# Expert weights in pairs: one transfer for a chunk's gate and up pieces, two rings of places for thirteen single ones

## The edit

The host lays gate and up of a chunk side by side (wgu, 16 KB for each partition) and the down pieces in a table of their own (wdown). A pair A, B is one transfer of 2 MB into a double place; a D piece is one of 1 MB into a single place. There are five double and three single places, still 13 MB. A double place is loaded again once its B has been used. The order of the queue is pair n, then the D that is used beside pair n-1; the four last D pieces are issued behind the last pair. The loop for overfull experts, which the data of this case do not enter, is adapted to the two tables.

```diff
+PAIR_PLACES, DOWN_PLACES = 5, 3
-LOADS = load_order()
-LOADED = {piece: n for n, piece in enumerate(LOADS)}
+def use_order():
+    order = []
+    for c in range(CHUNKS):
+        order.append(("h", c))
+        if c >= LAG:
+            order.append(("l", c - LAG))
+    return order + [("l", c) for c in range(CHUNKS - LAG, CHUNKS)]
+PAIR_USE = use_order()
+DOWN_USE = [(kind, c - 1) for kind, c in PAIR_USE if c]
+DOWN_USE.insert(len(DOWN_USE) - LAG, ("h", CHUNKS - 1))
+DOWN_USE.append(("l", CHUNKS - 1))
...
+        def landed(eng, kind, letter, c):
+            if letter == "D":
+                n = DOWN_TURN[kind, c]
+                eng.wait_ge(down_full[n % DOWN_PLACES], 16 * (n // DOWN_PLACES + 1))
+            else:
+                n = PAIR_TURN[kind, c]
+                eng.wait_ge(pair_full[n % PAIR_PLACES], 16 * (n // PAIR_PLACES + 1))
...
+            def load_pair(n, e):
+                to = pair_place(n, raw, more).rearrange("p b n -> p (b n)")
+                sp.dma_start(to, of_expert(wgu, e, PAIR_USE[n][1] % NC_E)).then_inc(pair_full[n % PAIR_PLACES], 16)
+            def load_down(n, e):
+                kind, c = DOWN_USE[n]
+                sp.dma_start(held(kind, "D", c), of_expert(wdown, e, c % NC_E)).then_inc(down_full[n % DOWN_PLACES], 16)
...
-            for n, (kind, letter, c) in enumerate(LOADS):
-                ...
-                if n >= SLOTS:
-                    was, its_letter, its_c = LOADS[n - SLOTS]
-                    ...
-                expert_load(n, expert[kind, k])
+            def ahead(d, n):
+                kind, c = DOWN_USE[d]
+                return c < CHUNKS - 1 and PAIR_TURN[kind, c + 1] <= n
...
+            load_pair(3, owner("l", 0))
+            downs = DOWN_PLACES
+            for n in range(PAIR_PLACES, len(PAIR_USE) + 2):
+                if n < len(PAIR_USE):
+                    was, its_c = PAIR_USE[n - PAIR_PLACES]
+                    used(was, "B", its_c)
+                    load_pair(n, owner(*PAIR_USE[n]))
+                last = len(DOWN_USE) if n > len(PAIR_USE) else n - 1
+                while downs < last and (n > len(PAIR_USE) or ahead(downs, n - 1)):
+                    was, its_c = DOWN_USE[downs - DOWN_PLACES]
+                    used(was, "D", its_c)
+                    load_down(downs, owner(*DOWN_USE[downs]))
+                    downs += 1
...
+    wgu = gu.transpose(0, 1, 3, 2, 4).reshape(NE * NC_E, P, 2 * PIECE)
+    wdown = dn.reshape(NE * NC_E, P, PIECE)
```

More of the change, by code:

```diff
@@ L160, in group, with encoder @@
     return [(kind, "A", c), (kind, "B", c)] + ([(kind, "D", c - 1)] if c else [])
-def load_order():
+def use_order():
     order = []
     for c in range(CHUNKS):
-        order += group("h", c)
+        order.append(("h", c))
         if c >= LAG:
[L169 to L173, removed]
-LOADS = load_order()
-LOADED = {piece: n for n, piece in enumerate(LOADS)}
-def encoder(nc, x, consts, rows, params, bmat, cmat, dmat, wmix, wglu, wrouter, wffn, tokens, out):
+            order.append(("l", c - LAG))
[4 more added lines that the diff above has]
+DOWN_USE.append(("l", CHUNKS - 1))
+PAIR_TURN = {use: n for n, use in enumerate(PAIR_USE)}
+DOWN_TURN = {use: n for n, use in enumerate(DOWN_USE)}
+def encoder(nc, x, consts, rows, params, bmat, cmat, dmat, wmix, wglu, wrouter, wffn, wgu, wdown, tokens, out):
     with ExitStack() as ctx:
@@ L309, in encoder @@
         mix_full = [sem(f"mix_full{i}") for i in range(2)]
-        raw_full = [sem(f"raw_full{i}") for i in range(SLOTS)]
+        raw_full = [sem(f"raw_full{i}") for i in range(RING)]
+        pair_full = [sem(f"pair_full{i}") for i in range(PAIR_PLACES)]
+        down_full = [sem(f"down_full{i}") for i in range(DOWN_PLACES)]
         block = ctx.enter_context(nc.Block())
@@ L351, in loads @@
                 if self.moe:
-                    turns = self.m * (3 * NC_E // RING) + turns + (-(-2 * PIECES // SLOTS) - HEAVY * (3 * NC_E // RING))
+                    turns = self.m * (3 * NC_E // RING) + turns - HEAVY * (3 * NC_E // RING)
                 return turns * 16 + (0 if self.slot(j) < SKIP else 16)
@@ L371, in walk, with pair_place, spot, held @@
                     step(j, 0, *order[j])
[L373 to L386, removed]
+        def pair_place(n, first, second):
+            k = 2 * (n % PAIR_PLACES)
+            return first[:, k:k + 2] if k < RING else second[:, k - RING:k - RING + 2]
+        def spot(kind, letter, c, first, second):
+            if letter == "D":
+                return second[:, 2 * PAIR_PLACES - RING + DOWN_TURN[kind, c] % DOWN_PLACES]
+            return pair_place(PAIR_TURN[kind, c], first, second)[:, 0 if letter == "A" else 1]
+        def held(kind, letter, c):
+            return spot(kind, letter, c, raw, more)
+        def low_half(letter, c):
+            return spot("h", letter, c, raw_low, more_low)
+        def landed(eng, kind, letter, c):
+            if letter == "D":
+                n = DOWN_TURN[kind, c]
[3 more added lines that the diff above has]
+                eng.wait_ge(pair_full[n % PAIR_PLACES], 16 * (n // PAIR_PLACES + 1))
         def columns(m):
@@ L468, in mixer @@
                 if l == DEPTH - 1:
-                    for n in (6, 7):
-                        expert_load(n, 0)
+                    load_pair(2, 0)
                     sp.wait_ge(s["cat_ready"], 2 * DEPTH)
-                    expert_load(10, 0)
+                    load_down(0, 0)
+                    load_pair(4, 0)
                     sp.wait_ge(s["unit_done"], unit(l, "out", 3) + 1)
-                    for n in (11, 12):
-                        expert_load(n, 0)
+                    load_down(1, 0)
+                    load_down(2, 0)
             def load(slot, index, free):
@@ L482, in load, with of_expert, used, load_again @@
                 sp.dma_start(raw[:, PLACE[slot]], src).then_inc(raw_full[slot], 16)
[L484 to L489, removed]
+            def of_expert(table, e, c):
+                at = e * NC_E + c
+                return table[at] if isinstance(at, int) else table[bass.ds(at, 1)].rearrange("a p n -> p (a n)")
+            def load_pair(n, e):
[4 more added lines that the diff above has]
+                sp.dma_start(held(kind, "D", c), of_expert(wdown, e, c % NC_E)).then_inc(down_full[n % DOWN_PLACES], 16)
+            def used(kind, letter, c):
+                if kind == "h":
+                    sp.wait_ge(s["piece_done"], BASE + count(letter, c) + 1)
+                else:
+                    sp.wait_ge(s["light_done"], count(letter, c) + 1)
+            def load_again(slot, src, free):
+                sp.wait_ge(s["lo_done"], free)
+                sp.dma_start(raw[:, PLACE[slot]], src).then_inc(raw_full[slot], 16)
             first = [((q + SKIP) % RING, q) for q in range(RING)]
@@ L499, in _, with owner @@
             base = 3 * NC_D
-            for j in range(RING):
-                if j not in LENT:
-                    load(j, base + j, base + j - RING + 1)
+            sp.wait_ge(s["lo_done"], base - 4)
+            load_pair(0, 0)
+            sp.wait_ge(s["lo_done"], base - 1)
+            load_pair(1, 0)
             sp.wait_ge(s["piece_done"], base)
-            mixer(1, [], [(j, base + j) for j in LENT])
+            mixer(1, [], [])
             sp.wait_ge(s["order_ready"], 1)
             expert = {("h", 0): 0}
-            for n, (kind, letter, c) in enumerate(LOADS):
-                if n < SLOTS and kind == "h":
-                    continue
+            def ahead(d, n):
+                kind, c = DOWN_USE[d]
+                return c < CHUNKS - 1 and PAIR_TURN[kind, c + 1] <= n
+            def owner(kind, c):
                 k = c // NC_E
@@ L514, in _ @@
                     expert[kind, k] = sp.value_load(order[0:1, e:e + 1], min_val=0, max_val=NE - 1)
-                if n >= SLOTS:
-                    was, its_letter, its_c = LOADS[n - SLOTS]
[L517 to L520, removed]
-                expert_load(n, expert[kind, k])
+                return expert[kind, k]
+            load_pair(3, owner("l", 0))
[11 more added lines that the diff above has]
+                    downs += 1
             sp.wait_ge(s["tables_ready"], 1)
@@ L531, in _, with again @@
                     n = sp.snap(m, min_val=HEAVY, max_val=2 * HEAVY)
-                    with sp.Fori(0, 3 * NC_E // RING) as g:
+                    def again(letter, c, p):
+                        src = of_expert(wdown if letter == "D" else wgu, e, c)
+                        if letter != "D":
+                            src = src[:, 0:PIECE] if letter == "A" else src[:, PIECE:2 * PIECE]
+                        return src, 3 * NC_E * n + (base - RING + 1) + p
+                    load_again(0, *again("A", 0, 0))
+                    load_again(1, *again("B", 0, 1))
+                    with sp.Fori(0, (NC_E - 2) // 2) as g:
                         for j in range(RING):
```

(36 more changed lines are left out.)

## The program it belongs to

```python
def moe_swiglu(h, w_router, b_router, w_gate, w_up, w_down):
    """Top-2-of-8 expert SwiGLU, softmax over the two selected router logits."""
    ...
    for e in range(N_EXPERTS):
        out = out + gates[:, e:e + 1] * swiglu(t, w_gate[e], w_up[e], w_down[e])

def swiglu(h, w_gate, w_up, w_down):
    return (jax.nn.silu(h @ w_gate) * (h @ w_up)) @ w_down
```

## The kernel as it stood

| what | before |
| --- | --- |
| time, median of 3 | 1450.02 us |
| time of the profiled execution | 1450.22 us |
| its span in the trace | 1448.4 us |
| TensorE (PE) busy | 1355.1 us, 94% |
| VectorE (DVE) busy | 874.6 us, 60% |
| ScalarE (ACT) busy | 702.6 us, 49% |
| moved by DMA | 435.60 MB, 66330 packets |
| chain that ended last | PE 62%, DMA 19%, DVE 10%, ACT 6% |
| median from issue to landing of a 1 MB piece into raw / more | 20.4 / 23.0 us |

### One profiled run, no edit

The page is one execution under the profiler, slowest core; times in us unless marked ns, Lnnn a source line. Parts: engine busy times, 40 slices in busy tenths (PEclk is TensorE's granted clock), DMA queues, the critical chain, the costliest instruction groups (busy, mean ns, idle before and its releaser), DMA issues.

```text
span 1448.4 us, 19211 instructions
## 1 busy us (share of the span) xinstructions
PE 1355.1 (94%) x7286; PEld 988.5 (68%) x7286; DVE 874.6 (60%) x1120; ACT 702.6 (49%) x1039; POOL 135.6 (9%) x111
## 2 busy tenths in 40 slices
PE   7997889999899779799999999999999999999996
PEld 6866558888787555676766676767676666676673
DVE  6888754544388875675554665465564555655543
ACT  4578444434346863344444454454544544544442
POOL 0455200000005640000000000000000000000000
PEclk9997999999899889899999999999999999999999
DMA  8541335444263123599999999999999999999994
GB/s 344 176 165 34 124 125 194 175 176 170 118 220 117 62 95 142 228 398 420 410 420 421 421 422 408 421 421 421 421 422 407 421 420 421 421 420 421 420 420 169
DMA packets 66330, 435.60 MB, mean 301 GB/s; under 512 B 8192, under 2 KB 14720, under 8 KB 16576
## 3 DMA queue, kind: packets, MB, share of 16 engines
q1 hardware_dynamic: 64848, 429.60, 73.6%
q0 software_dynamic: 1392, 4.78, 0.9%
HBM read 429.11 MB, written 2.10 MB: 298 GB/s over the span
## 4 chain that ended last, share of the span: by engine, by line
PE 62%; DMA 19%; DVE 10%; ACT 6%; issue 2%; SPq 1%; ACTq 0%; DVEq 0%
PE ps L2106 15%; DMA more<-wffn 11%; PE ps L2141 9%; PE ps L1994 7%; PE ps L2092 7%; DMA raw<-wffn 5%; PE ps L1973 4%; PE ps L2123 4%; PE ps L1761 4%; PE ps L1899 2%; PE ps L1876 2%; DMA cw<-cmat 2%; ACT uppers L712 1%; DVE raw_low L1288 1%; DVE raw L1241 1%
## 5 line engine op out<-in xcount | busy, mean ns | idle before, releaser
L1288 DVE TENSOR_TENSOR more_low<-more,uppers 128x2048 fp32r<-128x2048 f32 x89 | 203.0, 2291 | 111.5 <-ACT uppers L712 111.2
L1288 DVE TENSOR_TENSOR raw_low<-raw,uppers 128x2048 fp32r<-128x2048 f32 x79 | 180.2, 2290 | 93.5 <-ACT uppers L712 93.4
L712 ACT ACTIVATE uppers<-more 128x2048 fp32r<-128x2048 f32 x89 | 168.9, 1911 | 72.4 <-DMA more<-wffn 72.4
L2106 PE MATMUL ps<-uppers,xh 128*128 128x512 f32 x448 | 187.3, 418 | 10.5 <-DVE raw_low L1288 5.5
L712 ACT ACTIVATE uppers<-raw 128x2048 fp32r<-128x2048 f32 x79 | 149.9, 1910 | 66.5 <-DMA raw<-wffn 64.2
L2106 PE MATMUL ps<-uppers,xl 128*128 128x512 f32 x448 | 177.4, 396 | 0.0
L2106 PEld LDWEIGHTS ps<-uppers,xh 128*128 128x128 f32 x448 | 84.9, 190 | 70.0 <-DVE more_low L1288 18.6
L1994 PE MATMUL ps<-wsplit,xh 128*128 128x512 f32 (+1 forms) x352 | 112.5, 392 | 5.0 <-DVE hv L1314 3.4
L2141 PE MATMUL ps<-more,xlight 128*64 128x256 f32 x960 | 110.9, 383 | 0.0
L2141 PE MATMUL ps<-raw,xlight 128*64 128x256 f32 x832 | 96.2, 383 | 0.0
L2106 PEld LDWEIGHTS ps<-uppers,xl 128*128 128x128 f32 x448 | 85.4, 191 | 15.2
(11 more groups left out here) (317 smaller groups left out, 2306.1 us busy)
## 6 DMA issues: line engine op xcount, KB each, us to landing
raw<-wffn SPq DMA_DIRECT2D x189, 1024.0 KB, 20.4
more<-wffn SPq DMA_DIRECT2D x180, 1024.0 KB, 23.0
mixw<-wmix SPq DMA_DIRECT2D x12, 2048.0 KB, 8.2
cyt<-bmat SPq DMA_DIRECT2D x2, 2048.0 KB, 14.0
cw<-cmat SPq DMA_DIRECT2D x2, 2048.0 KB, 23.1
qk<-wglu SPq DMA_DIRECT2D x2, 1024.0 KB, 5.0
X<-x_in SPq DMA_DIRECT2D x2, 512.0 KB, 5.1
loc<-dmat SPq DMA_DIRECT2D x2, 512.0 KB, 23.7
```

The source lines that it names most:

```text
L712: nc.scalar.activation(uppers[:, k % UPPERS], held(n), ACT.Copy).then_inc(s["hi_done"], 1)
L1288: tt(low_half(n), held(n), uppers[:, k % UPPERS].bitcast(F32), ALU.subtract).then_inc(s["lo_done"], 1)
L2106: ins = mm(ps[:, gate_bank(c)], x2[:, fx, columns(m)], w2[:, f * 512:(f + 1) * 512], start=(fx == 0 and i == 0), stop=(fx == KT - 1 and i ...
```

## A guess before measuring

It took the expert stage to be bound by the weight stream, TensorE following closely. Minus 9 to 14 us for rate plus 10 us at the end gave plus 1 to minus 4, about 1448.5 us, range 1439 to 1460.

## On the chip

Run time went up by 0.73%.

The change makes the kernel slower: 1461.59 us (median of 6, 1459.9 to 1469.34) against 1449.91 us for the kernel before on the same chips. The ratio is 1.0073, with a 95% interval of 1.0043 to 1.0102 (it is worked out from the single runs, and differs a little from the quotient of the two medians, 1.0081); the two medians are 11.7 us apart. Where it matters I therefore also give times counted from the first product of the expert stage, which comes at 595 us; only from about 620 us on is the queue full.

The account below looks back on a forecast made before the run.

Parts of the forecast that it names:

- the gain in rate: Expert weight stream: pairs at 428 and the rest at 421 GB/s average 425.6, saving 9 us; 14 us with 432.
- two costs were put at nothing: Expert stage: nothing counted for TensorE trailing further behind the queue in the middle, nor for a longer 37 us tail.
- The upper bound of 14 us: Expert weight stream: the saving if loads with 16 KB for each partition ran at 432 GB/s, called thinkable.
- the 11 us in 700: Expert stage: TensorE is busy 688.91 of 700 us, so a faster stream can win about 11 us, no more.
- the last heavy D lands later by four pieces: Queue's end: three pieces follow this D instead of seven; four of 1.05 MB at 421 GB/s cost 10 us.
- the tail of 37 us behind this D "stays as long": Kernel end: the work behind the last heavy D was to keep its 37 us, adding nothing.
- 13 MB of places keep the queue full: Expert stage middle: the queue should always hold loads though TensorE trails further, so nothing was counted.
- The prediction's way to the other side: Expert stage: 16 KB rows no faster than 8 KB, the 10 us stand alone, 1460 us; slower by over 0.2%: 0.33.

## Looking back

### Why the prediction was wrong

The prediction was 1448.5 us, no change worth much, in a range of 1439 to 1460 us; the kernel took 1461.6 us, 11.7 us more than before. The main cause is the order of the queue, not the pairs: with the old 13 places and 8 KB rows and only the order changed (each down piece, D, one pair later, the last four D behind the last pair) the kernel took 1463.5 us against 1450.2, 13.4 us more. With the last heavy D of the changed kernel moved up ahead of the last light pair it took 1455.0 us, 6.6 us less. That cost the prediction had foreseen, at 10 us. What failed are the terms around it: the gain in rate was given too large, and two costs were put at nothing.

- That the stage is bound by the stream, and that loading pairs with 16 KB rows makes it faster: right. The rate was forecast to be 425.6 GB/s and is 425, from 421. The term was mis-sized. It was given as minus 9 to 14 us; with each pair split again into two transfers with 8 KB rows the last heavy D came 6.7 us later and the kernel took 5.0 us more. Whether the length of the rows or the size of the transfers does it is not shown, since both changed together. The upper bound of 14 us, from a rate of 432 that none of the rows it rested on showed, should have been left out; it also lies above the 11 us in 700, or 13 in 800, that the prediction itself said a faster stream could win. The Trainium skill, "DMA: Bandwidth & Descriptors", section "Where 436 GB/s comes from", puts the ceiling of the SBUF ports at 435 GB/s; 421 and 425 GB/s for the whole stage lie below it.
- That the last heavy D lands later by four pieces, 10 us counted from the queue's end: right in mechanism and nearly in size. With the order alone changed it came 11.4 us later, counted from the stage's first product (827.5 us after it, against 816.0).
- That the tail of 37 us behind this D "stays as long": this step failed. It grew to 41.0 us. Half of that is the clock. TensorE was busy for 0.83 of the 5 us from 1420 on, the granted clock in that stretch was 0.50, the lower of the two levels, and twelve products took 5.07 us in place of 3.02. The Trainium skill, "TensorE: Matmul & The Clock Gate", Part 1, gives 1.2 GHz for an array that has idled and 2.4 GHz for a busy one; the trace agrees here, with 422 ns for each product in place of 252. Another 1.7 us lies between the last result and the issue of its store (4.4 us against 2.7). It is 4.4 us in all four traces of kernels that load a pair as one transfer, and 2.7 us in the other four, the one with split pairs among them; why is not explained.
- That 13 MB of places keep the queue full, so that the middle costs nothing: this step failed too, though not in the middle. From 640 to 1400 us the share stays at 1.01. At the start of the stage, from 500 to 640 us, the kernel moved 24.9 MB where it had moved 26.3, 3.3 us at 421 GB/s, while with the new order on the old places it was 26.7 MB. At the end, from 1410 to 1415 us, ahead of the last heavy D, the rate was 347 GB/s, against 416 with the new order on the old places. Two kernels with the same order and the same 8 KB rows give the price of the rings as a whole: with 13 single places 1463.5 us, with five double and three single ones 1466.6 us, 3.0 us more. Which of the two kinds of place makes the hole is not shown for this order, since SyncE waited for both at the start (17.3 us for D places, 25.3 us for double ones). With the old order on the new rings it was the D places (35.4 us against 7.6): there the windows moved 22.4 MB and the kernel took 1455.5 us, although its rate was as high; with only the first D loads put one pair late again they moved 25.3 MB and it took 1451.7 us, the same as before (1452.0).

Put together, one change at a time: the order plus 13.4 us (1450.2 to 1463.5), the rings plus 3.0 (to 1466.6), a pair as one transfer minus 5.0 (to 1461.6). That is plus 11.4 us, and 11.7 were measured; each median is of four to six executions, 19 for the kernel before. The prediction had plus 10, nothing, and minus 9 to 14. The prediction's way to the other side, 1460 us, came near in time for the wrong reason: it had the rate gain nothing, but the rate was gained and lost again.

What stays open: with the start mended and the old order, the changed kernel only draws level with the one before, though its stream is 1% faster. In the traces its work on the last heavy D starts 1.6 us earlier than before, and the longer interval ahead of the store, 1.7 us, takes that away. A pair that must land whole seems to delay A by a piece (2.6 us in the one pair of traces that shows it), and 1 MB is still missing at the start; whether five D places would free the rest wasn't tried.

### What to carry to other kernels

When a stage is bound by a stream of weights, each transfer's place in the queue is worth its bytes divided by the rate: count, for the piece that the last long stretch of work waits for, how many bytes go ahead of it, before and after. If a change splits one ring of places into several, look at the start of the stage, where the queue is short and an issue that waits for the scarcer kind of place holds back all that stands behind it. Larger transfers with longer rows made the stream 1% faster, here 6.7 us; three pieces of 1 MB more ahead of the one that is waited for, 2.5 us each, undo that. And when work waits for its last piece, look at the granted clock behind the wait: here twelve products took 2 us longer.

### What the runs showed of the hardware

Loads with 16 KB for each partition in two thirds of the bytes ran at 425 GB/s, all with 8 KB at 421, at the same share of 1.01 of the DMA engines.

The second layer's mixer can take some 8 us longer at a lower clock, with the same work. In the profiled execution with the added wait for B the granted clock was 0.50 from 428 to 442 us, and TensorE was busy all of that time; the kernel before had 1.00. The windows from 436 us on:

```profile
436.00:444.00 8.00, 8.00 (x25) 6.59 (x25) 5.88 (x13) 2.90 (x8) 3.89 (x3) 0.55 0.00 0
```

```profile
436.00:444.00 8.00, 8.00 (x55) 6.68 (x54) 7.74 (x16) 5.42 (x16) 5.49 (x5) 1.00 0.41 129
```

The same 64 products (cw with cyt) at 424.2 us took 12.19 us there and 7.36 us in the kernel before. Just ahead of them TensorE had been idle for about as long in both, 0.51 and 0.75 us against 0.74 and 0.43. The last products with the mixer's weights start 8.2 us later, at 466.4 in place of 458.2 us. So the lower clock came behind nearly the same short gaps in one execution and not in the other. The added wait acts only in the expert stage, 150 us further on, and the kernel before has executions of about 1460 us too, so this is not the edit's doing; what makes the clock fall in some executions and not in others is not shown.
